# One-hot matrices for the expert coefficients: four tokens at a time, multiplied by the weights on POOL, in rings of eight, with two staging buffers

## Chip, cores and metric

One core of a Trainium2 chip runs the whole kernel. The metric is the device time of one execution in microseconds. Engines are named as in the profile: PE (matrix multiplications; PEld its weight loads), DVE (vector), ACT (scalar), POOL (GpSimd), SP (issues DMAs).

## What is computed

The reference is one encoder block over 1024 tokens of 1024 channels in float32: a Mamba-2 mixer beside neighbourhood attention, then a product-key expert layer (PEER), then a final norm. The change touches the expert layer alone. For every token and each of eight heads, 16 of 128 x 128 experts are picked; an expert has a row in `peer_u` and one in `peer_v`:

```python
eidx = jnp.take_along_axis(cidx, pos, axis=-1)          # i1 * 128 + i2
gate = jax.nn.softmax(top, axis=-1)
act = jax.nn.gelu(jnp.einsum('thkd,td->thk', u[eidx], xc))
return jnp.einsum('thk,thkd->td', gate * act, v[eidx])
```

A token has 8 x 16 = 128 picks, a tile is 128 tokens, and there are eight tiles.

## The kernel before

`stage_tail` holds all that matters here. Its second block is one long schedule of slots, written out by hand. Slot n = 128 i + j stands for pick j of tile i, from i = -1 to i = 8. Every engine has its own loop over the same slots, and tables (`fetch_at`, `sum_at`, `hot_at`, `part_mm_at`, `part_ev_at`, `unit_at`, `job_at` and others, lines 2387 to 2470) say what an engine does in a slot. Nothing holds the engines to the same slot but their semaphores; within an engine the order is that of the program.

Of `peer_u`, every pick's row is fetched. In slot n, POOL issues an indirect DMA (L2577) that brings one row of 4 KB to each of 128 partitions, 512 KB in all, into row n mod 6 of a ring; before it POOL waits until DVE has done slot n - 6. DVE waits for the row and takes its dot product with the normalised token (L2822). These 1024 slots are the beat of the stage.

Of `peer_v`, rows are fetched for five tiles (0, 1, 5, 6, 7; `SUMMED`) by L2570, on POOL too and ahead of L2577 in a slot. `fetch_slot` gives the slots: one in two and a half slots for tiles 0 and 1, which ends at slot 685, then one in each slot from 685 to 1068. PE adds them up with the weights spread in a matrix (L2900, `add_experts`), four rows at a time, in the slot of the last of the four. Seven ring rows serve until the 84th late fetch, then ten.

Tiles 2, 3 and 4 (`DENSE`) go another way. All their picks of one token are turned into a matrix of 128 x 128 coefficients, its expert numbers' two halves as row and column. `turn_picks` (PE) and `split_picks` (DVE) give each pick's halves and weight, in `pickT`. For each token u, `both_hot` (DVE) makes two matrices with a row for each pick: `hot_a` (L2746), which is 1 in the column of the first half, and `hot_b` (L2747), which holds the weight in the column of the second half. Each has a ring of four matrices. `make_parts` (PE, L2918) multiplies the two, for four tokens into one PSUM bank. In the slot after, ACT (L2612) copies the bank to the staging buffer `parts`, two ring rows of `peer_v` wide, which takes 16 tokens; then ACT issues a DMA (L2617) that stores it to `share_scr` in DRAM in pieces of 8 keys x 16 tokens, 512 B each. Before it fills the buffer again, ACT waits for that store. `parts` steps stand three slots apart where no other user of the bank `ps_turn` is in the way, from slot 393 to 489, 523 to 619 and 649 to 760. For the step in slot n, `both_hot` runs in slots n - 2 and n - 1:

```python
for r, before in enumerate((2, 2, 1, 1)):
    hot_at.setdefault(n - before, []).append(i * P + k * TURNS + r)
```

From slot 770 on, all of `peer_v` is read once as blocks of 2 MB with the stored shares of coefficients (`load_shares`, SP). PE multiplies them in 192 units of four matrix products (L2936, `multiply_block`), and DVE adds each to the sum of its tile (L2764, `add_block`). `DENSE_FROM` and `DENSE_TO` (770 and 1046) spread the units over the slots; `whole_sum` and the norm of the three tiles follow from `WHOLE_SUM` (slot 1050) on.

Beside all this, PE, ACT, DVE and SP work through `JOBS` (projections, attention and recurrence of the later tiles), in their slots, until about slot 764. They use the same engines, with their own PSUM banks (`ps_l`).

Of the kernel before, what the change touches and what calls it, by code (L numbers as in the profile page):

```python
# [51 lines left out]
SHARES = NKEYS // KEYS_TOGETHER  # L52
PART_KEYS, PART_TOKENS = 8, 16

# [1124 lines left out]
def stage_tail(nc, a, opener, banks, sem, ident, mod_scr, rpm_scr, n1_scr, qk_scr, zg_scr, v_scr, y_scr, h_scr, w_scr, kept_scr, share_scr, w_in, y_rstd, late_ssd, y_kept, out, s_out):  # L1179
# [13 lines left out]
    LANE_BANKS = 3  # L1193
    TURNS = 4
    ctx = ExitStack()
    with ctx:
# [14 lines left out]
        kept_row = ring[:, (RU + RV + 1) * DM:(RU + RV + 2) * DM]  # L1211
        parts = v_rows[:, RV - 2:RV, :].rearrange("p r d -> p (r d)")
        pick_row = v_rows[:, RV - 3, :].rearrange("p (s n) -> p s n", n=P)
        pickT, hot_a = pick_row[:, 0:3, :], pick_row[:, 4:4 + TURNS, :]
        hot_b = kept_row[:, RH * PICKS:RH * PICKS + TURNS * P].rearrange("p (s n) -> p s n", n=P)
        weight = kept_row[:, 0:RH * PICKS].rearrange("p (r n) -> p r n", r=RH)
# [79 lines left out]
            sem("f_accread"), sem("f_fmean"), sem("f_froot"), sem("f_fin"), sem("f_chain"))  # L1296
        picks_turned, picks_split, hot_a_done, hot_b_done = sem("g_turned"), sem("g_split"), sem("g_hota"), sem("g_hotb")
        part_mm, part_ev, s_stored = sem("g_partmm"), sem("g_partev"), sem("g_stored")
        s_block, s_part = [sem("g_block0"), sem("g_block1")], [sem("g_part0"), sem("g_part1")]
# [1034 lines left out]
        FETCH_AT = 45  # L2334
        PICK_TURN_AT, SPLIT_AT, PART_AT, PART_STEP = 4, 5, 9, 3
        EXP_LAG = 20
# [84 lines left out]
        v_row = [nv % (RV - 3) if nv < ALL_ROWS_FROM else (nv - ALL_ROWS_FROM) % RV for nv in range(len(SUMMED) * PICKS)]  # L2421
        v_before, v_turn, row_users = [], [], {}
# [7 lines left out]
        for s in range(len(v_grain)):  # L2430
# [8 lines left out]
            {ended_at[t] + after: t for t in SUMMED} for after in (FIN_AT, SQUARE_AT, ROOT_AT, NORM_AT, OUT_AT, BACK_AT))  # L2439
        pick_turn_at, split_at, hot_at, part_mm_at, part_ev_at = {}, {}, {}, {}, {}  # L2440
        turning = set(turn_i_at) | set(idxT_at) | set(turn_w_at) | set(spread_at)
        assert len(turning) == 4 * len(v_grain)
        for i, t in enumerate(DENSE):
            n = PICKS * (t + 1) + PICK_TURN_AT
            while turning & {n, n + 1}:
                n += 1
            pick_turn_at[n], split_at[n + 1] = i, i
            n += PART_AT - PICK_TURN_AT
            for k in range(P // TURNS):
                while turning & {n, n + 1}:  # L2450
# [48 lines left out]
        def load_shares(sp, c):  # L2499

            if c == 0:
                sp.wait_ge(p_mm, LANE_JOBS)
                sp.wait_ge(p_norm, TT)
                for r in range(MIX):
                    sp.wait_ge(s_keep[r], 16 * TT // MIX)
            if c >= 2:
                sp.wait_ge(block_mm, (c - 1) * UNITS_A_SHARE)
            sp.dma_start(v_block[:, c % 2, :, :], v_blocks[c]).then_inc(s_block[c % 2], 16)
            s, first = divmod(c * KEYS_TOGETHER, PART_KEYS)
            if first == 0:  # L2510
                if s == 0:
                    sp.wait_ge(s_stored, 16 * ND * P // PART_TOKENS)
                for i in range(ND):
                    sp.dma_start(shares[s % 2][i], share_scr[i][s].rearrange("b g n -> b (g n)")).then_inc(s_part[s % 2], 16)
# [6 lines left out]
        with nc.Block() as block:  # L2521
# [32 lines left out]
            def _(pool):  # L2554
                for i in range(TT + 1):
                    for j in slots(i):
                        n = i * PICKS + j
                        for m, k in fetch_at.get(n, ()):
                            nv = m * GRAIN + k
                            if nv == 0:  # L2560
                                pool.wait_ge(s_scaled, 32)
                                pool.wait_ge(p_mm, SPARE_DONE)
                            if k == 0:
                                pool.wait_ge(idxT_done, m + 1)
                            if v_before[nv] is not None:
                                pool.wait_ge(v_used, v_before[nv] // QUADS + 1)
                            elif nv >= ALL_ROWS_FROM:
                                pool.wait_ge(s_stored, 16 * ND * P // PART_TOKENS)
# [12 lines left out]
            def _(act):  # L2581
                for i in PHASES:
                    for j in slots(i):
# [22 lines left out]
                        if n in part_ev_at:  # L2606
                            k = part_ev_at[n]
                            group, turn = divmod(k * TURNS, PART_TOKENS)
                            act.wait_ge(part_mm, (k + 1) * TURNS)
                            if k and turn == 0:  # L2610
                                act.wait_ge(s_stored, 16 * group)
                            nc.scalar.activation(parts.rearrange("p (c t e) -> p t c e", t=PART_TOKENS, e=PART_KEYS)[:, turn:turn + TURNS, :, :],  # L2612
                                                 ps_turn[:, :].rearrange("p (t c e) -> p t c e", t=TURNS, e=PART_KEYS), ACT.Copy).then_inc(part_ev, 1)
                            if turn == PART_TOKENS - TURNS:
                                act.wait_ge(part_ev, k + 1)
                                d, g = divmod(group, P // PART_TOKENS)
                                nc.scalar.dma_start(share_scr[d][:, :, g, :].rearrange("c b n -> b c n"),  # L2617
                                                    parts.rearrange("p (c n) -> p c n", n=PART_KEYS * PART_TOKENS)).then_inc(s_stored, 16)
                        if n in spread_at:
# [20 lines left out]
            def _(v):  # L2640
# [99 lines left out]

                def both_hot(u):

                    if u >= TURNS:
                        v.wait_ge(part_mm, u - TURNS + 1)
                    k = u % P
                    nc.vector.tensor_scalar(hot_a[:, u % TURNS, :], every_key[:, :], pickT[:, 0, k:k + 1], None, ALU.is_equal).then_inc(hot_a_done, 1)  # L2746
                    nc.vector.tensor_scalar(hot_b[:, u % TURNS, :], every_key[:, :], pickT[:, 1, k:k + 1], pickT[:, 2, k:k + 1], ALU.is_equal, ALU.mult).then_inc(hot_b_done, 1)  # L2747

# [17 lines left out]
                def whole_sum(i):  # L2766
# [7 lines left out]
                    nc.vector.tensor_tensor_reduce(out=hit[:, :, :, :].rearrange("p a b c -> p (a b c)"), in0=residual[i], in1=residual[i], scale=1.0, scalar=0.0,  # L2774
                                                   op0=ALU.mult, op1=ALU.add, accum_out=s).then_inc(whole_sq, 1)

                def finish_sum(t):
# [26 lines left out]
                for i in PHASES:  # L2804
                    for j in slots(i):
# [18 lines left out]
                        if n in split_at:  # L2824
                            split_picks(split_at[n])
                        for u in hot_at.get(n, ()):
                            both_hot(u)
                        for q in added_at.get(n, ()):
# [19 lines left out]
            def _(pe):  # L2848
# [63 lines left out]
                def make_parts(k):  # L2912

                    pe.wait_ge(hot_a_done, (k + 1) * TURNS)
                    pe.wait_ge(hot_b_done, (k + 1) * TURNS)
                    turned_bank_read("parts", k)
                    for r in range(TURNS):
                        nc.tensor.matmul(ps_turn[:, r * P:(r + 1) * P], hot_b[:, r, :], hot_a[:, r, :], start=True, stop=True).then_inc(part_mm, 1)  # L2918

# [20 lines left out]
                for i in PHASES:  # L2940
                    for j in slots(i):
# [5 lines left out]
                        if n in turn_i_at:  # L2947
                            turn_index(turn_i_at[n])
                        for job, part in pe_at.get(n, ()):
# [3 lines left out]
                        if n in part_mm_at:  # L2953
                            make_parts(part_mm_at[n])
                        for q in unit_at.get(n, ()):
# [23 lines left out]
```

## Time and profile before

| | us |
|---|---|
| three runs: median (lowest, highest) | 4171.26 (4157.49, 4180.47) |
| the profiled execution | 4163.51 |
| its span, first to last instruction | 4161.3 |
| first and last dot product L2822 start | 923.1, 4050.7 |
| first and last matrix product L2918 start | 1951.2, 3144.8 |

The span is that of the trace, and all its times count from the span's start. PE's busy time overlaps that of its weight loads. A landing is the time from the issue of a DMA to the semaphore that tells of its end. Idle time of an engine is put down to the semaphore that came last.

### The profile page before, as it was taken

Reading aid. Unit: us, or ns where it says so; the run is one execution under the profiler, and the core shown is the slowest. Engines: PE = TensorE matmul, PEld = TensorE weight load, DVE = VectorE, ACT = ScalarE, POOL = GpSimd, SP = SyncE. Lnnn points to the kernel's source line nnn. Section 1 sums busy time; section 2 is a strip of 40 time slices with the busy share of each in tenths; the row PEclk is TensorE's granted clock in tenths of the full one; section 3 lists DMA queues with packets and bytes.
Section 4 is the critical chain, followed back from the end, with each engine's and each line's share of the span. In section 5 each row is a group of like instructions: output and inputs, shape, how many; then the busy total and the mean of one; then the engine's idle time right before and its main releaser. Section 6 shows DMA issues by size and latency. Waiting matters only on the chain. (4 is left out here: it accounts for less than half of the span.)

```text
span 4161.3 us, 43453 instructions
## 1 busy us (share of the span) xinstructions
PE 3294.9 (79%) x14737; PEld 1971.8 (47%) x14737; DVE 2713.7 (65%) x6146; ACT 894.5 (21%) x2099; POOL 1758.0 (42%) x1766
## 2 busy tenths in 40 slices
PE   6899998989757889767675737667586988988987
PEld 5787786544334333334333325343243555555554
DVE  5542446447688686788676788887565666666642
ACT  4323113412245111334111214341120000000000
POOL 1100305024455455554333545544355555555543
PEclk9999999999889999878787858788797999999998
DMA  8945865568999999999887987999899999999996
GB/s 219 266 134 163 224 187 183 185 239 336 358 322 350 410 406 415 361 328 320 292 334 287 370 319 256 338 338 375 324 350 387 409 410 409 409 409 409 409 394 238
DMA packets 490475, 1339.20 MB, mean 322 GB/s; under 512 B 61672, under 2 KB 181456, under 8 KB 482064
## 3 DMA queue, kind: packets, MB, share of 16 engines
q0 software_dynamic: 243472, 885.40, 56.8%
q1 hardware_dynamic: 196960, 425.23, 28.2%
q10 hardware_dynamic: 49824, 25.79, 2.1%
q8 instruction: 120, 1.97, 0.2%
q14 instruction: 99, 0.81, 0.1%
HBM read 1250.40 MB, written 115.23 MB: 328 GB/s over the span
## 5 line engine op out<-in xcount | busy, mean ns | idle before, releaser
L2822 DVE CUSTOM_DVE_ANT_0 ring<-ring,ps_n2F 128x1024 f32<-128x1024 f32 x1024 | 1233.0, 1218 | 536.5 <-DMA ring<-in_peer_u,idx 520.9
L2577 POOL DMA_INDIRECT ring<-in_peer_u,idx x1024 | 1005.2, 982 | 1217.9 <-DVE dots L2822 1025.5
L1791 PE MATMUL ps_l<-lane 128*128 128x512 f32 x1760 | 799.7, 609 | 65.0 <-ACT st L2121 27.2
L2570 POOL DMA_INDIRECT ring<-in_peer_v,idxT x640 | 622.0, 972 | 424.8 <-PE acc L2900 245.8
L2936 PE MATMUL ps_l<-lane 128*128 128x512 f32 x1280 | 583.5, 610 | 6.0 <-DMA lane<-share_scr_t 6.0
L1791 PEld LDWEIGHTS ps_l<-lane 128*128 128x128 f32 x1760 | 334.9, 195 | 488.5 <-issue 449.6
L2900 PE MATMUL acc<-ring,spread 128*32 128x512 f32 x2560 | 380.7, 721 | 232.4 <-DMA ring<-in_peer_v,idxT 232.2
L2936 PEld LDWEIGHTS ps_l<-lane 128*128 128x128 f32 x1280 | 396.4, 315 | 199.5 <-issue 63.1
L2900 PEld LDWEIGHTS acc<-ring,spread 128*32 128x32 f32 x2560 | 79.3, 123 | 457.2 <-issue 455.3
L2918 PE MATMUL ps_turn<-ring 128*128 128x128 f32 x768 | 134.4, 331 | 174.5 <-DVE ring L2747 70.9
L2918 PEld LDWEIGHTS ps_turn<-ring 128*128 128x128 f32 x768 | 123.3, 238 | 216.8 <-DVE ring L2746 123.0
L2612 ACT ACTIVATE ring<-ps_turn 128x512 f32<-128x512 f32 x96 | 57.4, 597 | 657.5 <-PE ps_turn L2918 360.7
L2746 DVE TENSOR_SCALAR ring<-every_key,ring 128x128 f32<-128x128 f32 x384 | 112.0, 292 | 114.0 <-PE ps_turn L2918 113.9
L1986 PE MATMUL ps_l<-lane 128*128 128x512 f32 x192 | 128.7, 760 | 45.7 <-DVE columns L2168 45.7
L567 POOL DMA_DIRECT2D bias<-rpb_scr x16 | 13.2, 829 | 325.0 <-PE ps_dt L851 277.5
L2747 DVE TENSOR_SCALAR ring<-every_key,ring 128x128 f32<-128x128 f32 x384 | 133.7, 348 | 0.0
L2605 ACT ACTIVATE dots<-dots 128x32 f32<-128x32 f32 x32 | 7.3, 229 | 584.3 <-DVE dots L2822 584.1
L2012 PEld LDWEIGHTS ps_l<-lane 128*64 128x64 f32 (+1 forms) x1664 | 69.5, 152 | 119.6 <-ACT lane L2056 78.4
L2076 ACT ACTIVATE st<-st,columns 128x512 f32<-128x512 f32 x128 | 92.1, 720 | 147.5 <-DVE columns L2168 146.3
L2764 DVE TENSOR_TENSOR st<-st,ps_l 128x512 f32<-128x512 f32 x124 | 84.7, 684 | 52.5 <-PE ps_l L2936 52.5
L2936 PE MATMUL ps_l<-lane,gin 128*128 128x512 f32 x256 | 116.7, 606 | 0.0
L2012 PE MATMUL ps_l<-lane 128*64 128x64 f32 (+1 forms) x1664 | 88.2, 249 | 34.7 <-ACT lane L2056 34.3
(401 smaller groups left out, 4902.4 us busy)
## 6 DMA issues: line engine op xcount, KB each, us to landing
lane<-kept_scr SPq DMA_DIRECT2D x44, 2048.0 KB, 10.8
lane<-in_peer_v SPq DMA_DIRECT2D x32, 2048.0 KB, 14.4
share_scr_t<-ring ACTq DMA_DIRECT2D x24, 1024.0 KB, 18.4
lane<-share_scr_t SPq DMA_DIRECT2D x40, 512.0 KB, 18.2
w_z<-in_w_in SPq DMA_DIRECT2D x16, 1024.0 KB, 6.3
adaB<-in_w_ada SPq DMA_DIRECT2D x16, 1024.0 KB, 6.4
ring<-in_peer_u,idx POOLq DMA_INDIRECT x1024, 9.5
kept_scr<-in_w_in SPq DMA_DIRECT2D x6, 2048.0 KB
```

The lines of the kernel that those rows point to most:

```text
L1791: last = nc.tensor.matmul(bank, inT[:, f % SETS, k, :], spare_half(c, k // 4)[:, k % 4, :] if weights is None else weights[:, k, :], start ...
L1986: nc.tensor.matmul(scores_bank(a_pass, u), qd[:, p % RP, i, :], kT[:, p % RP, k0:k0 + HALF], start=True, stop=True).then_inc(qk_done, 1)
L2012: last = nc.tensor.matmul(values_bank(a_pass, u)[side(hh), :], PT[keys, u % 2, b, side(hh)], V[keys, p % RP, tile, side(hh)], start=(j == ...
L2076: nc.scalar.activation(row[:, GRID_W:], row[:, GRID_W:], ACT.Exp, bias=least, scale=-1.0, accum_out=rsum[:, u % 4:u % 4 + 1]).then_inc(exp ...
L2570: pool.indirect_dma_start(v_rows[:, v_row[nv], :], None, a["peer_v"][0], bass.IndirectOffsetOnAxis(ap=idxT[:, m % 2, col:col + 1], axis=0) ...
L2577: pool.indirect_dma_start(u_rows[:, n % RU, :], None, a["peer_u"][0], bass.IndirectOffsetOnAxis(ap=idx[:, i % RI, j:j + 1], axis=0)).then_ ...
L2746: nc.vector.tensor_scalar(hot_a[:, u % TURNS, :], every_key[:, :], pickT[:, 0, k:k + 1], None, ALU.is_equal).then_inc(hot_a_done, 1)
L2747: nc.vector.tensor_scalar(hot_b[:, u % TURNS, :], every_key[:, :], pickT[:, 1, k:k + 1], pickT[:, 2, k:k + 1], ALU.is_equal, ALU.mult).the ...
L2822: nc.vector.tensor_tensor_reduce(out=u_rows[:, n % RU, :], in0=u_rows[:, n % RU, :], in1=ps_n[:, :], scale=1.0, scalar=0.0, op0=ALU.mult, ...
L2900: last = nc.tensor.matmul(acc[q * QUAD:(q + 1) * QUAD, cols], spread[:, m % 2, c0:c0 + QUAD], v_rows[:, v_row[nv], cols], start=(g == 0 an ...
L2918: nc.tensor.matmul(ps_turn[:, r * P:(r + 1) * P], hot_b[:, r, :], hot_a[:, r, :], start=True, stop=True).then_inc(part_mm, 1)
L2936: last = nc.tensor.matmul(bank, share[:, first + k, :], v_block[:, c % 2, k, half * HALF:(half + 1) * HALF], start=(k == 0), stop=(k == KE ...
```

## The change

In `both_hot`'s place stands `make_hots`: for four tokens at once, DVE makes the two comparisons as two operations of 128 x 512, without the weights. POOL then multiplies `hot_b` by the weights, in place. `hot_a` and `hot_b` become rings of eight matrices. The slots are: comparisons at n - 5 (DVE), weights at n - 4 (POOL, after the fetch of `peer_v` and ahead of the fetch of `peer_u` of that slot), products at n (PE, now ahead of the slot's jobs), eviction at n + 2 (ACT). PE waits for POOL's semaphore. The buffer `parts` becomes two of one ring row each, for 8 tokens; `PART_TOKENS` is 8, so a piece of a store is 256 B and there are 48 stores. A buffer is filled again when the store before the last has landed.

With it go other due times. The steps now stand in slots 396 to 495, 526 to 625 and 652 to 760. Late fetches of `peer_v` start at one in 1.8 slots for 40 rows, then come at four in three slots until they have caught up with the old times; six ring rows serve until the 40th late fetch. The dense multiplication runs over slots 776 to 1064, and `WHOLE_SUM` is 1068. The computation is the same.

```diff
-PART_KEYS, PART_TOKENS = 8, 16
+PART_KEYS, PART_TOKENS = 8, 8
...
-    TURNS = 4
+    TURNS, HOTS = 4, 8
+    EARLY_ROWS = 6
...
-        PICK_TURN_AT, SPLIT_AT, PART_AT, PART_STEP = 4, 5, 9, 3
+        PICK_TURN_AT, PART_AT, PART_STEP, LATE_SLOW = 4, 12, 3, 40
...
-            m = v_grain[s]
-            if m < GRAINS * DENSE[0]:
+            late = s * GRAIN + k - len(BEFORE) * PICKS
+            if late < 0:
                 return FETCH_AT + int(pace * (s * GRAIN + k))
-            return m * GRAIN + FETCH_AT + k
-
-        ALL_ROWS_FROM = PICKS * len(BEFORE) + 84
+            first = (DENSE[-1] + 1) * PICKS + FETCH_AT
+            if late < LATE_SLOW:
+                return first + late * 9 // 5
+            return max(first + late, first + LATE_SLOW * 9 // 5 + 6 + (late - LATE_SLOW) * 3 // 4)
+
+        ALL_ROWS_FROM = PICKS * len(BEFORE) + LATE_SLOW
...
-                part_mm_at[n], part_ev_at[n + 1] = i * P // TURNS + k, i * P // TURNS + k
-                for r, before in enumerate((2, 2, 1, 1)):
-                    hot_at.setdefault(n - before, []).append(i * P + k * TURNS + r)
+                part_mm_at[n], part_ev_at[n + 2] = i * P // TURNS + k, i * P // TURNS + k
+                hot_at[n - 5], weigh_at[n - 4] = i * P // TURNS + k, i * P // TURNS + k
...
-        DENSE_FROM, DENSE_TO, DENSE_LAG = PICKS * 6 + 2, PICKS * TT + 22, 2
+        DENSE_FROM, DENSE_TO, DENSE_LAG = PICKS * 6 + 8, PICKS * TT + 40, 2
...
+                        if n in weigh_at:
+                            k = weigh_at[n]
+                            u = k * TURNS
+                            rows = hot_b[:, u % HOTS:u % HOTS + TURNS, :]
+                            pool.wait_ge(hot_done, k + 1)
+                            nc.gpsimd.tensor_tensor(rows, rows, pickT[:, 2, u % P:u % P + TURNS].unsqueeze(2).broadcast_to([P, TURNS, P]), ALU.mult).then_inc(hot_weighed, 1)
...
-                            if k and turn == 0:
-                                act.wait_ge(s_stored, 16 * group)
+                            if group >= 2 and turn == 0:
+                                act.wait_ge(s_stored[group % 2], 16 * (group // 2))
...
+                def make_hots(k):
+
+                    u = k * TURNS
+                    if u >= HOTS:
+                        v.wait_ge(part_mm, u + TURNS - HOTS)
+                    shape = [P, TURNS, P]
+                    ring_at, picks = slice(u % HOTS, u % HOTS + TURNS), slice(u % P, u % P + TURNS)
+                    keys = every_key[:, :].unsqueeze(1).broadcast_to(shape)
+                    nc.vector.tensor_tensor(hot_a[:, ring_at, :], keys, pickT[:, 0, picks].unsqueeze(2).broadcast_to(shape), ALU.is_equal)
+                    nc.vector.tensor_tensor(hot_b[:, ring_at, :], keys, pickT[:, 1, picks].unsqueeze(2).broadcast_to(shape), ALU.is_equal).then_inc(hot_done, 1)
...
-                    pe.wait_ge(hot_a_done, (k + 1) * TURNS)
-                    pe.wait_ge(hot_b_done, (k + 1) * TURNS)
+                    pe.wait_ge(hot_weighed, k + 1)
```

## Rows read from the trace of the kernel before

**Rows 1.** The page: busy time, share of the span and instructions by engine.
```profile
PE 3294.9 (79%) x14737; PEld 1971.8 (47%) x14737; DVE 2713.7 (65%) x6146; ACT 894.5 (21%) x2099; POOL 1758.0 (42%) x1766
```

**Rows 2.** Windows: stretch, its length, busy us (instructions) by engine, clock, DMA share, GB/s.
```profile
1951.00:3145.00 1194.00, 785.55 (x4028) 433.21 (x4026) 898.16 (x2450) 273.76 (x685) 550.57 (x560) 0.80 0.88 326
3163.00:4050.00 887.00, 782.64 (x2564) 473.51 (x2556) 544.62 (x1143) 39.23 (x95) 492.84 (x517) 0.95 1.02 408
4052.00:4161.00 109.00, 84.17 (x320) 43.82 (x320) 32.19 (x44) 2.79 (x8) 36.88 (x38) 0.86 0.64 234
```

**Rows 3.** Line L2822 from 1155 to 1923 us, then from 1942 to 3140 us, with waits.
```profile
L2822 DVE CUSTOM_DVE_ANT_0 ring<-ring,ps_n2F x296: 1199/1218/1223, 1160.5 to 1922.6; 128x1024 f32<-128x1024 f32 x148
...
L2822 DVE CUSTOM_DVE_ANT_0 ring<-ring,ps_n2F x369: 1197/1217/1223, 1941.1 to 3137.7; 128x1024 f32<-128x1024 f32 x185
...
  DMA ring<-in_peer_u,idx: 74.2, 34
```

**Rows 4.** Waits from 1951 to 3145 us: who for whom, us in total, times, longest.
```profile
ACT ring L2612 <- DMA share_scr_t<-ring: 296.8, 18, 33.0
...
PE acc L2900 <- DMA ring<-in_peer_v,idxT: 34.6, 6, 12.9
```

**Rows 5.** Timeline of ACT from 2798 us: start, duration, instruction, idle before it.
```profile
2801.88 0.60 ACT L2612 ACTIVATE ring<-ps_turn 128x512 f32<-128x512 f32 x1 [3.02 <-PE ps_turn L2918]
2802.51 0.37 ACTq L2617 DMA_DIRECT2D share_scr_t<-ring  x1
...
2831.56 0.60 ACT L2612 ACTIVATE ring<-ps_turn 128x512 f32<-128x512 f32 x1 [25.64 <-DMA share_scr_t<-ring]
```

**Rows 6.** The stores of L2617 in the whole span: issue to landing.
```profile
DMA to landing us min/median/max: 5.8/18.4/32.9
```

**Rows 7.** Groups of DVE from 1951 to 3145 us: busy, mean ns, idle before.
```profile
L2822 DVE CUSTOM_DVE_ANT_0 ring<-ring,ps_n2F 128x1024 f32<-128x1024 f32 x369 | 443.7, 1216 | 82.1 <-DMA ring<-in_peer_u,idx 76.4 <-ACT ps_n2F L2592 1.7
L2747 DVE TENSOR_SCALAR ring<-every_key,ring 128x128 f32<-128x128 f32 x380 | 132.3, 348 | 0.0
L2746 DVE TENSOR_SCALAR ring<-every_key,ring 128x128 f32<-128x128 f32 x380 | 110.9, 292 | 114.0 <-PE ps_turn L2918 113.9
L2822 DVE DVE_READ_ACCUMULATOR2_ANT dots<- 128x1 f32 x369 | 30.5, 83 | 0.0
```

**Rows 8.** Lines L2764 and L2283 in the whole span: duration ns min/median/max.
```profile
L2764 DVE TENSOR_TENSOR st<-st,ps_l x124: 680/683/689, 3209.9 to 4110.7; 128x512 f32<-128x512 f32 x124
...
L2283 POOL TENSOR_TENSOR ring<-lane,ring x2: 8828/8890/8952, 848.6 to 862.6; 128x4096 f32<-128x4096 f32 x2
```

**Rows 9.** DMA queues from 1951 to 3145 us: packets, MB, share of 16 engines.
```profile
q10 hardware_dynamic: 47472, 24.12, 6.8%
```

**Rows 10.** Fetches L2577 from 1951, from 2300, from 2800 to 3145 us: landing.
```profile
DMA to landing us min/median/max: 4.4/6.7/18.3
...
DMA to landing us min/median/max: 4.2/7.0/15.8
...
DMA to landing us min/median/max: 5.1/9.7/17.8
```

**Rows 11.** Timeline of DVE, then of POOL, near 2811 us.
```profile
2809.79 1.22 DVE L2822 CUSTOM_DVE_ANT_0 ring<-ring,ps_n2F 128x1024 f32<-128x1024 f32 x1 [5.41 <-DMA ring<-in_peer_u,idx]
2810.94 0.08 DVE L2822 DVE_READ_ACCUMULATOR2_ANT dots<- 128x1 f32 x1
...
2811.29 0.94 POOL L2577 DMA_INDIRECT ring<-in_peer_u,idx  x1 [4.83 <-DVE dots L2822]
2812.53 0.94 POOL L2570 DMA_INDIRECT ring<-in_peer_v,idxT  x1 [0.31 <-issue]
```

**Rows 12.** The chain that ended last, in order of time, near its end.
```profile
4101.59 1.85 PE acc L2900 x16
4103.44 10.62 PE ps_l L2936 x24
```

**Rows 13.** Waits of POOL from 923 to 1951 us.
```profile
POOL ring L2570 <- PE acc L2900: 29.3, 5, 12.3
```

More of the change, by code:

```diff
@@ L1211, in stage_tail @@
         kept_row = ring[:, (RU + RV + 1) * DM:(RU + RV + 2) * DM]
[L1212 to L1215, printed above, removed]
+        parts = v_rows[:, RV - 2:RV, :]
+        hots = v_rows[:, EARLY_ROWS:EARLY_ROWS + 2, :].rearrange("p r (s n) -> p (r s) n", n=P)
+        hot_a, hot_b = hots[:, 0:HOTS, :], hots[:, HOTS:2 * HOTS, :]
+        pickT = kept_row[:, RH * PICKS:RH * PICKS + 3 * P].rearrange("p (s n) -> p s n", n=P)
         weight = kept_row[:, 0:RH * PICKS].rearrange("p (r n) -> p r n", r=RH)
@@ L1296, in stage_tail @@
             sem("f_accread"), sem("f_fmean"), sem("f_froot"), sem("f_fin"), sem("f_chain"))
-        picks_turned, picks_split, hot_a_done, hot_b_done = sem("g_turned"), sem("g_split"), sem("g_hota"), sem("g_hotb")
-        part_mm, part_ev, s_stored = sem("g_partmm"), sem("g_partev"), sem("g_stored")
+        picks_turned, picks_split, hot_done, hot_weighed = sem("g_turned"), sem("g_split"), sem("g_hot"), sem("g_hotweighed")
+        part_mm, part_ev, s_stored = sem("g_partmm"), sem("g_partev"), [sem("g_stored0"), sem("g_stored1")]
         s_block, s_part = [sem("g_block0"), sem("g_block1")], [sem("g_part0"), sem("g_part1")]
@@ L2413, in fetch_slot @@
         def fetch_slot(s, k):
-            m = v_grain[s]
-            if m < GRAINS * DENSE[0]:
+            late = s * GRAIN + k - len(BEFORE) * PICKS
+            if late < 0:
                 return FETCH_AT + int(pace * (s * GRAIN + k))
-            return m * GRAIN + FETCH_AT + k
-        ALL_ROWS_FROM = PICKS * len(BEFORE) + 84
-        v_row = [nv % (RV - 3) if nv < ALL_ROWS_FROM else (nv - ALL_ROWS_FROM) % RV for nv in range(len(SUMMED) * PICKS)]
+            first = (DENSE[-1] + 1) * PICKS + FETCH_AT
[3 more added lines that the diff above has]
+        ALL_ROWS_FROM = PICKS * len(BEFORE) + LATE_SLOW
+        v_row = [nv % EARLY_ROWS if nv < ALL_ROWS_FROM else (nv - ALL_ROWS_FROM) % RV for nv in range(len(SUMMED) * PICKS)]
         v_before, v_turn, row_users = [], [], {}
@@ L2439, in stage_tail @@
             {ended_at[t] + after: t for t in SUMMED} for after in (FIN_AT, SQUARE_AT, ROOT_AT, NORM_AT, OUT_AT, BACK_AT))
-        pick_turn_at, split_at, hot_at, part_mm_at, part_ev_at = {}, {}, {}, {}, {}
+        pick_turn_at, split_at, hot_at, weigh_at, part_mm_at, part_ev_at = {}, {}, {}, {}, {}, {}
         turning = set(turn_i_at) | set(idxT_at) | set(turn_w_at) | set(spread_at)
@@ L2444, in stage_tail @@
             n = PICKS * (t + 1) + PICK_TURN_AT
-            while turning & {n, n + 1}:
+            while turning & {n, n + 1, n + 2}:
                 n += 1
-            pick_turn_at[n], split_at[n + 1] = i, i
+            pick_turn_at[n], split_at[n + 2] = i, i
             n += PART_AT - PICK_TURN_AT
             for k in range(P // TURNS):
-                while turning & {n, n + 1}:
+                while turning & {n, n + 1, n + 2}:
                     n += 1
-                part_mm_at[n], part_ev_at[n + 1] = i * P // TURNS + k, i * P // TURNS + k
-                for r, before in enumerate((2, 2, 1, 1)):
-                    hot_at.setdefault(n - before, []).append(i * P + k * TURNS + r)
+                part_mm_at[n], part_ev_at[n + 2] = i * P // TURNS + k, i * P // TURNS + k
+                hot_at[n - 5], weigh_at[n - 4] = i * P // TURNS + k, i * P // TURNS + k
                 n += PART_STEP
@@ L2511, in load_shares @@
                 if s == 0:
-                    sp.wait_ge(s_stored, 16 * ND * P // PART_TOKENS)
+                    for r in range(2):
+                        sp.wait_ge(s_stored[r], 16 * ND * P // PART_TOKENS // 2)
                 for i in range(ND):
@@ L2567, in _ @@
                             elif nv >= ALL_ROWS_FROM:
-                                pool.wait_ge(s_stored, 16 * ND * P // PART_TOKENS)
+                                for r in range(2):
+                                    pool.wait_ge(s_stored[r], 16 * ND * P // PART_TOKENS // 2)
                             col = k % QUADS * BATCHES + k // QUADS
@@ L2609, in _ @@
                             act.wait_ge(part_mm, (k + 1) * TURNS)
-                            if k and turn == 0:
-                                act.wait_ge(s_stored, 16 * group)
-                            nc.scalar.activation(parts.rearrange("p (c t e) -> p t c e", t=PART_TOKENS, e=PART_KEYS)[:, turn:turn + TURNS, :, :],
+                            if group >= 2 and turn == 0:
+                                act.wait_ge(s_stored[group % 2], 16 * (group // 2))
+                            nc.scalar.activation(parts[:, group % 2, :].rearrange("p (c t e) -> p t c e", t=PART_TOKENS, e=PART_KEYS)[:, turn:turn + TURNS, :, :],
                                                  ps_turn[:, :].rearrange("p (t c e) -> p t c e", t=TURNS, e=PART_KEYS), ACT.Copy).then_inc(part_ev, 1)
@@ L2617, in _ @@
                                 nc.scalar.dma_start(share_scr[d][:, :, g, :].rearrange("c b n -> b c n"),
-                                                    parts.rearrange("p (c n) -> p c n", n=PART_KEYS * PART_TOKENS)).then_inc(s_stored, 16)
+                                                    parts[:, group % 2, :].rearrange("p (c n) -> p c n", n=PART_KEYS * PART_TOKENS)).then_inc(s_stored[group % 2], 16)
                         if n in spread_at:
@@ L2775, in whole_sum @@
                                                    op0=ALU.mult, op1=ALU.add, accum_out=s).then_inc(whole_sq, 1)
+                    v.wait_ge(whole_sq, i + 1)
                 def finish_sum(t):
@@ L2825, in _ @@
                             split_picks(split_at[n])
-                        for u in hot_at.get(n, ()):
-                            both_hot(u)
+                        if n in hot_at:
+                            make_hots(hot_at[n])
                         for q in added_at.get(n, ()):
@@ L2912, in make_parts @@
                 def make_parts(k):
-                    pe.wait_ge(hot_a_done, (k + 1) * TURNS)
-                    pe.wait_ge(hot_b_done, (k + 1) * TURNS)
+                    pe.wait_ge(hot_weighed, k + 1)
                     turned_bank_read("parts", k)
                     for r in range(TURNS):
-                        nc.tensor.matmul(ps_turn[:, r * P:(r + 1) * P], hot_b[:, r, :], hot_a[:, r, :], start=True, stop=True).then_inc(part_mm, 1)
+                        nc.tensor.matmul(ps_turn[:, r * P:(r + 1) * P], hot_b[:, (k * TURNS + r) % HOTS, :], hot_a[:, (k * TURNS + r) % HOTS, :], start=True, stop=True).then_inc(part_mm, 1)
                 def multiply_block(q):
@@ L2948, in _ @@
                             turn_index(turn_i_at[n])
+                        if n in part_mm_at:
+                            make_parts(part_mm_at[n])
                         for job, part in pe_at.get(n, ()):
```

8 lines of the change are left out of this document (removed).

## The prediction

> **What bounds the kernel now.** I read the page's totals first, then busy time by stage, then the rate of the dot products, then the waits of each stage, then single instructions. The whole has no full engine: PE is busy 79% of the span, DVE 65%, POOL 42% [rows 1]. By stage it is otherwise [rows 2]. From 3163 to 4050 us the sixteen DMA engines are busy for the whole stretch (share 1.02) at 408 GB/s: that stage is bound by bytes. From 1951 to 3145 us, where the coefficient matrices of the three dense tiles are made, their share is 0.88 and PE is busy 66%: no engine is full, so waits set the pace. The dot product L2822 runs once per slot and gives the rate: from 1160.5 to 1922.6 us, 295 steps, 2.58 us a slot; from 1941.1 to 3137.7 us, 368 steps, 3.25 us a slot [rows 3]. Making the matrices thus costs 368 x 0.67 = 246 us over the plain rate. Part of that is the wait that the change attacks: ACT waited 296.8 us in 18 waits before L2612 for a store to DRAM [rows 4]. One such wait is in [rows 5]: the store is issued at 2802.51, the next eviction starts at 2831.56 after 25.64 us idle. The median store lands after 18.4 us, the slowest after 32.9 [rows 6], and the next eviction is due three slots later, about 9.8 us.
>
> **The change, part by part.** All sums are made against the profiled execution: 4163.5 us, its span 4161.3; the median of the three runs shown is 7.8 us higher.
>
> DVE's comparisons. Removed: 384 of L2746 and 384 of L2747, 132.3 + 110.9 us busy in the stage for 380 each [rows 7]. Added: 192 tensor_tensor of 128x512. The nearest row is L2764, 683 ns for the same shape (one of its inputs lies in PSUM) [rows 8], so 131 us. DVE gets back some 112 us of busy time. In a stage where DVE is busy 898 of 1194 us [rows 2] this is worth nothing by itself: it is off the path wherever DVE waits for something else. Bounds: 0 to 112 us gained.
>
> Staging. Two buffers of 8 tokens instead of one of 16. There are 48 stores for 24, and a store may now take until the group after the next begins, nine slots, over 23 us even at 2.58 us a slot. The median landing fits, so I take ACT's 296.8 us as gone; what it was worth on the path is at most the 246 us above. A store still has 2048 packets, now of 256 B, so the packets double. In the stage q10 moved 47472 packets in 6.8% of sixteen engines' time [rows 9]: 0.068 x 1194 x 16 / 47472 = 27 ns each. No row isolates 256 B writes from that queue; a packet costs between half of 27 ns (bytes alone: nothing added) and 27 ns (count alone: 49152 x 27 / 16 = 83 us of the sixteen engines added). I take 30 us for the small packet. The engines had 1194 x 0.12 = 143 us free, so I cost it at nothing on the path; the cover is that free share.
>
> The Trainium skill, page "DMA: Bandwidth & Descriptors", section Specifications, says that a transfer needs 512 B or more for line rate and that below that the engine does a read-modify-write. It speaks against this change, which goes from 512 B to 256 B. If that doubled a packet to 55 ns, the stores would take 98304 x 55 / 16 = 338 us instead of 81, and the free 143 us would not hold them; as estimate, up to 115 us more in this stage if nothing else paces it.
>
> The wait on POOL: this is the term that decides. POOL runs the fetches of rows of peer_u, and by the gate of its ring (row n goes where row n-6 was) it may be six slots ahead of DVE. It uses that: a fetch lands after a median of 6.7 to 9.7 us in this stage [rows 10], more than two slots, and yet DVE idled for it only 74.2 us in 34 waits [rows 3]. The new multiplication stands in POOL's stream at slot p-4, ahead of that slot's fetch, and waits for comparisons that DVE makes at slot p-5, after the dot product of p-5. So each time POOL reaches it, it must wait until DVE has used up every row fetched so far. Six slots of lead become none, 96 times, and what is queued behind the waiting instruction is just what DVE needs next. One cycle, from one end of comparisons to the next, three slots on: release of POOL 0.27 us (DVE's accumulator read ends at 2811.02, POOL starts at 2811.29 [rows 11]); the multiplication, 8890 ns for 128x4096 [rows 8], an eighth, 1.11; 0.30 to POOL's next instruction [rows 11]; issue to landing 6.7 (the median of the first part of this stage [rows 10]); three dot products at 1.22, 3.66; DVE's other work, (898 - 443.7 - 30.5 - 243.2) / 369 = 0.49 us a slot [rows 2, 7], of which two slots' worth is not under the wait, 0.97; the next comparisons, 2 x 0.68 = 1.37. Together 14.4 us, where three slots take 9.8 now. The landing has wide ends: 4.2 (the fastest [rows 10]) makes 11.9, and 10.9 with all other work hidden; 9.7 makes 17.4. I take 6.7: an emptied queue lands sooner, but blocks of 2 MB and rows of peer_v share the engines.
>
> The schedule has 95 intervals between the 96 comparisons: 84 of three slots, nine with 27 slots more among them, and two gaps between tiles with 52 more; from slot 391 to 759 there are four more. 95 x 14.4 = 1368; 27 x 1.7 (dot product and other work) = 46; 56 x 2.58 = 144; in all 1558 us where the trace shows 1197 [rows 3]: **+361**. The waits for stores and for PE's banks disappear under this; they are not subtracted again.
>
> Fetches of peer_v. The new due times leave 36 more rows of 0.52 MB for after slot 768 (303 fetched by then instead of 339). There bytes bound: 18.9 MB / 0.408 = **+46**. Two shares of the dense multiplication move from there past slot 1024, 4.9 MB: **-12**. After slot 1024 some 27 units remain instead of 15, on PE, which with L2936 and L2900 makes the chain there; six units take 10.62 us [rows 12]: **+21**. WHOLE_SUM moves from 1050 to 1068, level with tile 7's last row, so two whole sums of three operations and three norms of 1.2 us each, which were under fetches, come behind or between: **+11**. Six rows instead of seven for early peer_v: POOL waited 29.3 us for PE there with seven [rows 13]; I take **+5**, bounds 0 and 30. Together +71 (+20 to +100).
>
> Sum: 4163.5 + 361 + 71 = 4596 us.
>
> **Rivals.** (A) The forecast, the emptied ring at near 14.4 us a cycle: 4596, own range 4380 to 4800; 0.60.
> (B) The same ring, cheap: landings near the minimum and all of DVE's other work under them, 10.9 to 12 us a cycle. 95 x 10.9 + 190 = 1226, +29, and +30 for the rest: 4222, to 4380 at 12. For it: in the stage's first part fetches land from 4.4 us. 0.20.
> (C) The other side: POOL's wait costs nothing, DVE finds its rows there all the same, and the store waits are gone. The stage runs at the plain 2.58 us a slot, 949 us, -248; +71: 3987. It decides where a cycle falls below (1197 - 190 - 71) / 95 = 9.9 us, which needs landings of 2.2 us; the fastest on record is 4.2. Against it stands only that the waits named may hide under each other differently than I see. 0.07, with values between.
> (D) DMA bound by small packets, ring harmless. If a 256 B packet cost 55 ns, the engines' work in the stage is 1194 x 0.88 + 257 less 50 for the moved rows, 1258 us: +61, +71, 4296. 0.03, and where A holds it is hidden under the idle ring. By the Trainium skill's rule above this would be the outcome of C.
> (E) Two landings in a row in each cycle, since PE too needs rows of peer_v that POOL issues late, and comparisons wait for PE's banks: 18 us a cycle and more, 4163.5 + 703 + 71 = 4938. For it: PE idled 34.6 us in the stage for those rows even now [rows 4]. 0.10.
>
> **How the numbers follow.** A measurement can tell 0.5%, 21 us, from no change. Slower: A, B, D and E, less what B and C leave near zero: 0.91. Faster 0.06, same 0.03. The range leaves out C and the cheap end of B below, most of E above: 4300 to 4860.
>
> **What would show it.** DVE's wait for peer_u rows before L2822 in this stage rises from 74 us to over 500, as some 96 long waits of 5 to 8 us; POOL waits at its new multiplication 96 times for DVE; the dot products' rate in the stage is above 4 us a slot; ACT's wait for stores is near nothing; the new multiplication is near 1.1 us; q10 has twice the packets. It is wrong if DVE's wait for peer_u stays under 150 us in this stage, or if the rate is under 3.2 us.

## The result and the profile after

The changed kernel takes 4658.95 us (median of four runs, 4654.72 to 4661.11), where the kernel before takes 4165.89 us beside it: 1.118 times as long (95% interval 1.114 to 1.121). The forecast was 4596 us, 10.2% above the 4171.26 us of the three runs shown before.

The page of the changed kernel, against [rows 1], with two rows of its 40 slices (busy share in tenths), and then its chain of waits by line:

```profile
PE 3337.1 (72%) x14737; PEld 1975.5 (42%) x14737; DVE 2671.3 (57%) x5570; ACT 893.2 (19%) x2099; POOL 1856.3 (40%) x1862
...
PE   6899998997677876745455244555645788888898
...
DMA  8837755688999999766667656766767999999996
```

```profile
DMA ring<-in_peer_u,idx 10%; DMA ring<-in_peer_v,idxT 6%; PE ps_l L2950 4%; POOL ring L2588 2%; PE acc L2915 2%; POOL ring L2575 2%; DVE ring L2837 1%; POOL ring L2582 1%; DMA share_scr_t<-ring 1%; DVE ring L2761 0%; DVE ring L2760 0%; PE ps_turn L2932 0%; DVE hit L2693 0%; DVE st L2778 0%; DVE e_f L2703 0%
```

In the chain, POOL's fetches of `peer_u` (L2588) and its multiplication (L2582) stand beside the landings of rows of both tables, and the stores are 1% of it. PE does the same work in 72% of a longer span. The DMA engines, at 9 tenths or more just before and after, drop to 5 to 7 tenths in slices 17 to 31: the time is lost there. The stage by stage view has the columns of [rows 2]:

```profile
1947.00:3580.00 1633.00, 814.69 (x3934) 439.69 (x3934) 861.18 (x1894) 274.63 (x689) 617.24 (x625) 0.72 0.67 229
3613.00:4518.00 905.00, 780.94 (x2632) 450.94 (x2624) 536.66 (x1133) 39.10 (x97) 520.46 (x543) 0.93 1.03 409
4518.00:4658.00 140.00, 116.39 (x408) 70.05 (x408) 40.95 (x57) 2.79 (x8) 35.99 (x38) 0.92 0.64 231
```

While the coefficient matrices are made, the DMA share is 0.67 where it was 0.88, and PE is busy 50% where it was 66%. PE's granted clock in the stage is lower too, 0.72 for 0.80, but that is not what makes it longer: in the whole stage DVE, which sets the beat, waits 13 us for PE. The dot product is L2837 now. This is that line from slot 391 to 759, the same 368 steps as the second row of [rows 3], with DVE's waits:

```profile
L2837 DVE CUSTOM_DVE_ANT_0 ring<-ring,ps_n2F x369: 1200/1221/1223, 1947.0 to 3579.8; 128x1024 f32<-128x1024 f32 x185
...
  DMA ring<-in_peer_u,idx: 737.5, 210
```

1632.8 us where it was 1196.6: 4.44 us a slot for 3.25. DVE waited 737.5 us for rows of `peer_u`, where it waited 74.2; that is in 210 waits, 78 of them over 4 us, so often for more than one row of a cycle. The waits of the stage say for what (columns of [rows 4]):

```profile
POOL ring L2582 <- DVE ring L2761: 845.4, 95, 18.2
DVE ring L2837 <- DMA ring<-in_peer_u,idx: 737.5, 210, 12.9
...
PE acc L2915 <- DMA ring<-in_peer_v,idxT: 442.4, 30, 34.5
```

POOL stood 845.4 us at the new multiplication, in 95 of its 96 places. ACT's wait for a store is not among the rows any more; of the 296.8 us of [rows 4] nothing is left. PE waited 442.4 us for rows of `peer_v` (34.6 before): those come from the same stalled queue.

One cycle on POOL, then on DVE (columns of [rows 5]):

```profile
2577.62 1.04 POOL L2582 TENSOR_TENSOR ring<-ring 128x512 f32<-128x512 f32 x1 [9.84 <-DVE ring L2761]
2578.80 0.98 POOL L2588 DMA_INDIRECT ring<-in_peer_u,idx  x1
2580.09 0.95 POOL L2575 DMA_INDIRECT ring<-in_peer_v,idxT  x1 [0.30 <-issue]
2581.34 0.95 POOL L2588 DMA_INDIRECT ring<-in_peer_u,idx  x1 [0.30 <-issue]
2582.60 0.95 POOL L2588 DMA_INDIRECT ring<-in_peer_u,idx  x1 [0.31 <-issue]
2583.85 0.95 POOL L2575 DMA_INDIRECT ring<-in_peer_v,idxT  x1 [0.30 <-issue]
2591.46 1.95 POOL L2582 TENSOR_TENSOR ring<-ring 128x512 f32<-128x512 f32 x1 [6.66 <-DVE ring L2761]
```

```profile
2576.85 0.68 DVE L2761 TENSOR_TENSOR ring<-every_key,ring 128x512 f32<-128x512 f32 x1
2584.64 1.22 DVE L2837 CUSTOM_DVE_ANT_0 ring<-ring,ps_n2F 128x1024 f32<-128x1024 f32 x1 [7.11 <-DMA ring<-in_peer_u,idx]
...
2587.58 1.22 DVE L2837 CUSTOM_DVE_ANT_0 ring<-ring,ps_n2F 128x1024 f32<-128x1024 f32 x1 [1.70 <-DMA ring<-in_peer_u,idx]
...
2588.94 1.22 DVE L2837 CUSTOM_DVE_ANT_0 ring<-ring,ps_n2F 128x1024 f32<-128x1024 f32 x1
...
2590.70 0.68 DVE L2761 TENSOR_TENSOR ring<-every_key,ring 128x512 f32<-128x512 f32 x1
2591.30 1.22 DVE L2701 TENSOR_TENSOR hit<-hit,where_f 128x1024 bf16<-128x1024 bf16 x1
```

POOL idles 9.84 us before its multiplication at 2577.62, until DVE's comparison that began at 2576.85. Only then, at 2578.80, is the next row of `peer_u` asked for. DVE has it 5.8 us later, at 2584.64, after 7.11 us idle. The next but one fetch, at 2581.34, is used at 2587.58. Then come the comparisons, and POOL may go on. From comparison to comparison that is 13.85 us for three slots.

Of the whole difference of the two spans, 4658.7 - 4161.3 = 497.4 us, the starts of dot products (slots 0 to 1023 by count) give: up to slot 391, 5.9; slots 391 to 759, 436.2; from there to slot 1023, 25.5; the end, 29.8.

### The profile page after: what moved, and what is told of

It is laid out like the page before. It is cut to its first block and busy times, and to the rows that moved or that the text cites. A ratio compares the mean times of both kernels' runs of the same rounds, so it can differ in the third digit from the quotient of the medians.

```text
span 4658.7 us, 43027 instructions
## 1 busy us (share of the span) xinstructions
PE 3337.1 (72%) x14737; PEld 1975.5 (42%) x14737; DVE 2671.3 (57%) x5570; ACT 893.2 (19%) x2099; POOL 1856.3 (40%) x1862
## 3 DMA queue, kind: packets, MB, share of 16 engines
q8 instruction: 119, 1.95, 0.2%
## 5 line engine op out<-in xcount | busy, mean ns | idle before, releaser
L2837 DVE CUSTOM_DVE_ANT_0 ring<-ring,ps_n2F 128x1024 f32<-128x1024 f32 x1024 | 1236.9, 1218 | 1252.7 <-DMA ring<-in_peer_u,idx 1236.9
L2588 POOL DMA_INDIRECT ring<-in_peer_u,idx x1024 | 1004.9, 981 | 755.6 <-DVE dots L2837 507.6
L2915 PE MATMUL acc<-ring,spread 128*32 128x512 f32 x2560 | 416.7, 781 | 693.8 <-DMA ring<-in_peer_v,idxT 693.3
L2582 POOL TENSOR_TENSOR ring<-ring 128x512 f32<-128x512 f32 x96 | 105.4, 1098 | 853.8 <-DVE ring L2761 845.4
L851 PE MATMUL ps_x<-n_hi,w_x_hi 128*128 128x512 f32 x256 | 104.0, 406 | 14.5 <-DVE w_x_lo L686 14.5
```

The source lines that it names most:

```text
L851: last = nc.tensor.matmul(bank, stationary(left, k), moving(right, k), start=(k == 0 and n == 0), stop=(k == KD - 1 and n == 2))
L2582: nc.gpsimd.tensor_tensor(rows, rows, pickT[:, 2, u % P:u % P + TURNS].unsqueeze(2).broadcast_to([P, TURNS, P]), ALU.mult).then_inc(hot_we ...
L2588: pool.indirect_dma_start(u_rows[:, n % RU, :], None, a["peer_u"][0], bass.IndirectOffsetOnAxis(ap=idx[:, i % RI, j:j + 1], axis=0)).then_ ...
L2837: nc.vector.tensor_tensor_reduce(out=u_rows[:, n % RU, :], in0=u_rows[:, n % RU, :], in1=ps_n[:, :], scale=1.0, scalar=0.0, op0=ALU.mult, ...
L2915: last = nc.tensor.matmul(acc[q * QUAD:(q + 1) * QUAD, cols], spread[:, m % 2, c0:c0 + QUAD], v_rows[:, v_row[nv], cols], start=(g == 0 an ...
```

## Experiments

Each ran beside the kernel before on the same chip. "Stage" is the time from the dot product of slot 391 to that of slot 759.

**The multiplication six slots behind its comparisons.**

```diff
-hot_at[n - 5], weigh_at[n - 4] = ...
+hot_at[n - 5], weigh_at[n + 1] = ...
```

> The changed kernel, with POOL's multiplication by the weights moved from slot n - 4 to slot n + 1, six slots behind the comparisons it waits for, so that the ring of six rows can stay full; all else is kept (packets of 256 B, two staging buffers, all due times). Emptied ring: the wait of DVE for rows of peer_u in the stage falls from 737 us to about 80, the stage (dot products of slots 391 to 759) from 1633 us to 1000 to 1150, and the time to 4020 to 4180 us. Rival, small packets or the new due times cost the time: it stays at 4550 us or more.

Measured: 4041.05 us, 0.968 of the kernel before (0.964 to 0.973). The dot products of the stage, with DVE's wait, and two waits of the stage:

```profile
L2837 DVE CUSTOM_DVE_ANT_0 ring<-ring,ps_n2F x369: 1195/1216/1223, 1942.1 to 2954.0; 128x1024 f32<-128x1024 f32 x185
...
  DMA ring<-in_peer_u,idx: 52.0, 31
```

```profile
ACT ring L2623 <- DMA share_scr_t<-ring: 144.5, 17, 21.3
...
POOL ring L2582 <- DVE ring L2761: 113.7, 53, 7.9
```

One number moved takes 618 us off. The stage falls to 1011.9 us and DVE's wait in it to 52.0 us. POOL still waits 113.7 us at the multiplication, where it does no harm. The rival is out: the packets, the two buffers and all the due times are in this kernel too.

**The multiplication three slots behind its comparisons.** `weigh_at[n - 2]`.

> The changed kernel with the multiplication at slot n - 2, so that three rows instead of one are asked for when POOL stops. Emptied ring: each slot of lead gives back about 1.7 to 3 us in a cycle, so the stage falls by 95 x 4 to 5 us, and the time to 4200 to 4350 us, between the changed kernel and the one with the multiplication at n + 1. Rival, the cost is in POOL's having another instruction at all, or in the packets: no change, over 4600 us.

Measured: 4193.34 us in a single run, stage 1171.0 us, between the two as the emptied ring has it, and 7 us below the range that was expected:

```profile
L2837 DVE CUSTOM_DVE_ANT_0 ring<-ring,ps_n2F x369: 1196/1220/1223, 1939.6 to 3110.6; 128x1024 f32<-128x1024 f32 x185
```

**The multiplication eight slots behind its comparisons.** `weigh_at[min(n + 3, PICKS * 6 - 6)]`.

> The multiplication at slot n + 3, eight slots behind its comparisons (762 for the last), so that the ring's own gate has passed them already. POOL's wait at the multiplication falls from what it is at n + 1 to near zero; if the emptied ring is the only cost of that wait, n + 1 had little left: 4015 to 4045 us. Rival, PE then gets the matrices too late, and the slots between matter: 4060 us or more.

Measured: 4049.64 us (0.972; 0.969 to 0.975), stage 1014.7 us. POOL's wait at the multiplication is gone. The time lies 5 us above the range expected and is not to be told from that at n + 1, so what POOL still waited there cost nothing. With the two above, the stage by slots of lead is 1633 (one), 1171 (three), 1012 (six), 1015 (eight): the first two slots of lead are worth 462 us, the next three 159, the last two nothing.

**The multiplication on DVE.** `nc.gpsimd.tensor_tensor` becomes `nc.vector.tensor_tensor`, right behind the comparisons in `make_hots`.

> The changed kernel with the multiplication by the weights as a third operation of 128x512 on DVE, right behind the comparisons; POOL waits for nothing new. DVE gets 96 x 0.69 = 66 us more. Emptied ring: 4060 to 4220 us, somewhat above the kernel with POOL's multiplication at n + 1. Rival, packets or due times: 4550 us or more.

Measured: 4073.65 us (0.975; 0.971 to 0.980). The third operation is 66.4 us busy; over the multiplication on POOL at n + 1 it costs 33 us.

**The wait alone, in the kernel before.**

```diff
+if n in part_mm_at:
+    pool.wait_ge(hot_b_done, (part_mm_at[n] + 1) * TURNS)
 if i < TT:
     if j % GRAIN == 0:
```

> The kernel before, with nothing of the change but a wait: in slot n, ahead of the fetch of peer_u, POOL waits for the comparisons that DVE made up to slot n - 1 for the products of slot n (96 waits, no multiplication). Emptied ring: each cycle costs nearly what it costs in the changed kernel, less 1.4 us for the multiplication and its gap, 95 x 13.8 + 190 = 1500 us in the stage, 4400 to 4550 us. Rival, the wait is free and the other parts cost: within 30 us of the kernel before.

Measured: 4553.75 us, 1.091 of the kernel before (1.086 to 1.096). The stage's dot products with DVE's wait, then POOL's wait:

```profile
L2824 DVE CUSTOM_DVE_ANT_0 ring<-ring,ps_n2F x369: 1196/1221/1223, 1936.0 to 3520.0; 128x1024 f32<-128x1024 f32 x185
...
  DMA ring<-in_peer_u,idx: 646.6, 223
```

```profile
POOL ring L2579 <- DVE ring L2749: 845.4, 92, 17.9
```

A wait with no work behind it makes the kernel before 379 us slower (4175.21 beside it), 4 us more than the range allowed; the stage takes 1584.0 us where 1500 were expected. It takes POOL as long as in the changed kernel, 845.4 us.

**The multiplication left out, the wait kept.** In the changed kernel POOL only waits, and PE waits for `hot_done`. The weights are left out of the result.

> The changed kernel with POOL's multiplication left out and its wait at slot n - 4 kept; PE waits for the comparisons alone. What is left out: the weights of the picks, so the coefficients are ones. The multiplication is 1.04 to 1.96 us in each cycle and stands ahead of the fetch: 95 x 1.1 to 1.25 = 105 to 120 us less than 4659 if it lies wholly on the path, 4540 to 4555 us. Rival, the cost is the work POOL does and not the wait: near 4041 us.

Measured: 4581.36 us (1.099; 1.095 to 1.104), 78 us less than the changed kernel, where 105 to 120 were expected; stage 1547.1 us, 86 less. So 0.9 us of each multiplication is on the path, and by far most of the loss is the wait.

**The fetches of peer_u ahead.** After a multiplication POOL holds the fetches of `peer_v` back for two slots:

```diff
+if n in fetch_at:
+    held_back.append(n)
-for m, k in fetch_at.get(n, ()):
+for m, k in [mk for f in (held_back if n > hold else ()) for mk in fetch_at[f]]:
...
 if n in weigh_at:
+    hold = n + 2
```

> The changed kernel, the multiplication at slot n - 4, with one change of order on POOL: the fetches of peer_v of the two slots after a multiplication are issued behind the fetch of peer_u of the second of these slots. In the changed kernel most cycles have one fetch of peer_v among the three of peer_u that DVE waits for. If the rows behind the first come late because POOL issues them one by one with that one between: 67 x 1.2 to 1.4 us less, 4560 to 4590 us. Rival, the rows are late for the DMA engines' sake or PE's: within 20 us of 4659 or above.

Measured: 4615.80 us (1.108; 1.103 to 1.112), 43 us less, stage 1587.4 us and DVE's wait 661.1 us. That is neither of the two figures written down: the order of the fetches counts, at half the size expected.

**Stores one at a time.** The multiplication at n + 1; ACT waits for the store just issued.

```diff
-if group >= 2 and turn == 0:
-    act.wait_ge(s_stored[group % 2], 16 * (group // 2))
+if group >= 1 and turn == 0:
+    act.wait_ge(s_stored[(group - 1) % 2], 16 * ((group - 1) // 2 + 1))
```

> The kernel with the multiplication at slot n + 1, with one thing taken back: ACT fills a staging buffer only when the store just issued has landed, so the second buffer gives no overlap; packets stay at 256 B. If the two buffers bring the gain: ACT's wait for stores rises from 144 us to over 300 us and the time by 60 to 150 us over 4041. Rival, with fewer tokens the store is short enough and the gain came from the rings and the due times: within 20 us of 4041.

**The old staging.** The multiplication at n + 1; one buffer of 16 tokens, pieces of 512 B, and the wait of the run above.

> The kernel with the multiplication at slot n + 1, with the staging of before: one buffer of 16 tokens, 24 stores in pieces of 512 B, each awaited before the next group. If packets of 256 B cost more than they look, this is faster than the kernel with serial stores of 256 B; if a store's landing goes by its count of packets, one store in 12 slots is awaited half as often: 4060 to 4130 us, less than the serial one. If the two buffers bring nothing: within 20 us of 4041.

Measured: 4197.33 us (1.009; 1.005 to 1.012) and 4187.28 us (1.005; 1.004 to 1.007). ACT's wait for stores from 1942 to 3150 us, in the first and in the second:

```profile
ACT ring L2623 <- DMA share_scr_t<-ring: 381.9, 27, 29.0
```

```profile
ACT ring L2623 <- DMA share_scr_t<-ring: 346.5, 20, 30.5
```

The second buffer is worth 156 us here, just above the range expected. Without it, two short stores or one long cost nearly the same, and the long one, at 4187 us for 4060 to 4130, was not as cheap as I had expected: 20 waits for a store of 1 MB (median landing 21.7 us) weigh nearly as much as 27 for one of 512 KB (10.1 us).

**The two buffers alone, in the kernel before.** `PART_TOKENS = 8`, two buffers with a semaphore each; comparisons, weights, rings and due times as before.

> The kernel before, with nothing of the change but the two staging buffers of 8 tokens and the packets of 256 B. If the gain of the kernel with the multiplication at n + 1 is that of the buffers, all or nearly all of it is here: 4030 to 4090 us. Rival, the rings of eight and the earlier comparisons are needed for it, since PE and DVE wait for each other's matrices: 4120 us or more.

Measured: 4057.86 us (0.974; 0.969 to 0.978). ACT's wait for stores, of 296.8 us:

```profile
ACT ring L2614 <- DMA share_scr_t<-ring: 97.3, 9, 18.1
```

113 us of gain (4170.74 beside it) come with the buffers alone. The intervals of this kernel and of the one with the multiplication at n + 1 overlap. The fairer comparison is with the next run, which has the same old due times: it is 23 us faster than this one, and the intervals still overlap by a little. What the larger rings and earlier comparisons add is small, some 20 us if anything.

**The old due times.** The multiplication at n + 1; `fetch_slot` returns `first + late`, ten ring rows from the 84th late fetch, `DENSE_TO` 1046.

> The kernel with the multiplication at slot n + 1, with the due times of peer_v's late fetches and the end of the dense multiplication as before (one row a slot from slot 685, DENSE_TO 1046, ten ring rows from the 84th late fetch on). By the prediction's terms the new due times cost 46 - 12 + 21 + 11 = 66 us behind slot 768, and what they relieve in the stage is small: 3975 to 4010 us. Rival, bytes are only moved: the stage loses what the end wins, 4030 to 4060 us.

Measured: 4034.98 us (0.969; 0.967 to 0.971). The rival had it. The stage is 1063.4 us, 51 longer than with the new times; from slot 759 to 1023 it is 34 us shorter (910.7 for 945.1), and the end 30 us shorter. What is saved behind slot 759 is nearly all paid ahead of it.

**The old end of the dense multiplication.** The multiplication at n + 1, the new fetches, `DENSE_TO` 1046.

> The kernel with the multiplication at slot n + 1, with the dense multiplication ending at slot 1046 as before (and whole sums from 1050), late fetches as in the change. By the prediction's terms its later end cost 21 + 11 - 12 = 20 us: 4015 to 4030 us. Rival, the end is paced by the same bytes and the same units of PE wherever they stand: 4035 to 4045 us.

Measured: 4023.16 us (0.965; 0.961 to 0.969), in the range that the prediction's terms gave, and the fastest median of the study. By the totals it is not clear of the kernel with the multiplication at n + 1 (0.968; 0.964 to 0.973), but the stretches of the two traces bear the terms out: the end is 29.9 us shorter, for 32, and from slot 759 to 1023 it is 13.1 us longer, for 12. Beside the run above, which differs in the fetches alone, it is 47.5 us longer behind slot 759 (958.2 for 910.7), where the term of the moved rows was 46, and 56.7 us shorter in the stage.

## Why the prediction was right

**What bounds the kernel before.** Right: the waits for stores were in the way. Two buffers in the kernel before gain 113 us of the 246 that the matrices cost over the plain rate. In the changed kernel ACT's waits are gone, as the prediction had it, but with the slower stage: in the kernels that are not slowed down they are not gone, 97.3 us with the two buffers alone and 144.5 us with the multiplication at n + 1.

**The wait on POOL.** Right in place, sign and size: lead, order and queue were as read, and 379 us follow from the wait alone. The term was +361, measured 436. What was mis-sized is the cycle, 14.4 us. Over the 84 cycles of three slots in the trace, from the end of L2761 to the next end, the mean is 15.05. That makes 55 us of the 75 that are missing; the other 20 lie in the eleven longer intervals. The near hit of the cycle is in part luck, since its two halves were wrong in opposite directions.

The first half was too high. From that end to the first dot product the mean is 6.5 us (release 0.08, multiplication 1.10, gap 0.15, issue to dot product 5.19), where 0.27 + 1.11 + 0.30 + 6.7 = 8.4 were summed: a row asked for by an emptied queue was there sooner.

The second half was too low, 8.5 for 6.0. It took the rows behind the first to be there when DVE is ready, but DVE idles for 2.1 us of this half. POOL issues the rows one by one, in 68 of the 84 cycles with a row of `peer_v` between, as at 2580.09 above. The run with `peer_v` held back takes 45 us off the stage; there the mean cycle is 14.47 and the idle time of its second half 1.46, about a third less. What makes the rest of it is not shown. DVE's other work was low as well, 1.66 us in this half for 0.97. The sum took the busy times of [rows 7] off DVE's total one by one, though these instructions overlap at their edges. With no overlap taken off twice, the other work is 0.77 us a slot before and 0.80 after, for 0.49.

**DVE's comparisons.** 0.68 us each, as taken from [rows 8]. With the multiplication on POOL at n + 1 or on DVE, DVE's time is a matter of some 30 us. It was right to cost it at nothing.

**Staging and packets.** Right at nothing for this kernel: ACT waits for no store, and the engines' share is 0.67. A packet of 256 B is priced by its queue (columns of [rows 9]):

```profile
q10 hardware_dynamic: 97582, 24.79, 7.0%
```

That is 0.070 x 1633 x 16 / 97582 = 18.7 ns a packet, between 13.7 and 27.4, and the stores took 0.070 x 1633 = 114 us of the sixteen engines for 0.068 x 1194 = 81, 33 more where 30 were taken. The runs with one store at a time show the same at nearly equal load: 18.5 ns a packet of 256 B (share 0.89) and 27.0 ns a packet of 512 B with the old staging (0.87). By the Trainium skill's rule (page "DMA: Bandwidth & Descriptors", section Specifications) a write below 512 B pays for a read-modify-write. The section gives no price; the doubled packet that the prediction set against it is not what the traces show, since a packet got shorter, though by bytes it is 1.4 times as dear.

**Behind slot 759.** Predicted +66 and +5 ahead of the stage: 34 for the fetches less the two shares (measured 25.5), 32 for the end (29.8), 5 for the early rows (5.9). Only for kernels whose ring is full was a term missing: there the moved fetches relieve the stage by as much as they cost later.

**Rivals.** B fell with the second half of the cycle; its upper figure was also summed too high, since 12 us a cycle makes 1330 us in the stage and 4368 in all, not 4380. C decides where a cycle is below 9.9 us; the runs with lead reach it, this kernel does not. E was half right: PE's wait for `peer_v` rose to 442 us, but DVE waits only 13 us for PE in the stage, so it did not add a second landing to the cycle. D never came to bear, with the engines at 0.67.

## What to carry to other kernels

A wait put into the queue of the engine that prefetches costs its own length and the lead of everything behind it. Count the slots between the producer of what it waits for and the fetch that stands behind it, and compare them with the time that a fetch takes to land, its slow landings included. In this kernel one slot of distance made the stage 621 us longer than six did. Three slots, 7.7 us at the plain rate and about the median landing of 6.3 to 7.9 us, still cost 159 us. Six, as many as the ring has rows, were enough. Here five slots of distance in one table were worth 618 us, and moved the same change from 12% slower to 3% faster.

## What the runs showed of the hardware

- POOL's multiplication of 128x512 takes 1.04 us, but 1.95 at 2591.46 above, when DVE began at 2591.30 a tensor_tensor with both inputs in SBUF. That accords with the Trainium skill, page "GPSIMD Engine Reference", section Specifications: POOL shares its SBUF interfaces with DVE, with contention when a DVE instruction has two SBUF inputs. The prediction had not weighed it, and in the changed kernel it costs next to nothing: 5 of the 96 multiplications take 1.95 us, the others 1.04 to 1.15. Either engine can be the one that is held up. In the run with the multiplication eight slots behind, it often stands beside DVE's comparison, and there POOL takes its 1.05 us while DVE's 0.69 become as much as 1.89. DVE starts first in both cases, so the order of the starts does not tell which one pays:

```profile
2328.73 1.05 POOL L2582 TENSOR_TENSOR ring<-ring 128x512 f32<-128x512 f32 x1
```

```profile
2328.45 1.89 DVE L2760 TENSOR_TENSOR ring<-every_key,ring 128x512 f32<-128x512 f32 x1
```

- A store's landing goes by its size and by what else is under way. The same 48 stores of 512 KB land after a median of 6.3 us in the changed kernel (share of the DMA engines 0.67), of 10.1 us one at a time (0.89), and of 22.5 us with the multiplication at n + 1, where the engines are full (0.99) and two stores may be under way. Stores of 1 MB take twice as long at like shares: 13.1 us with the wait alone (0.69), 21.7 us with the old staging (0.87). So part of the waits for stores comes back just when the rest gets faster: 144.5 us with the multiplication at n + 1. The first row below is of the changed kernel, the others of the one at n + 1.

```profile
DMA to landing us min/median/max: 3.8/6.3/25.3
```

```profile
DMA to landing us min/median/max: 4.0/22.5/47.4
```

```profile
1942.00:2954.00 1012.00, 746.39 (x3926) 415.85 (x3922) 850.88 (x1893) 274.45 (x688) 631.88 (x618) 0.85 0.99 366
```
